# Layer-0 start of a diffusion backbone: first modulation by feature chunks between the context products, loads in another order

## The chip, the cores and the metric

One Trainium2 chip; the program runs on its 8 cores at once, each core with its own data and no exchange between them. The metric is the device time in microseconds of the slowest core for one execution.

## The reference, cut to what matters

A transformer with four layers is applied to context tokens and to latent tokens. Each layer modulates its input, projects it, mixes it by attention and by pooling, and goes on with a feed-forward part:

```python
def _trunk_layer(x, mods, attend, ...):
    sh1, sc1, g1, sh2, sc2, g2 = mods          # SiLU(cond) @ w_mod[l] + b_mod[l], split in six
    h = x * (1.0 + sc1) + sh1
    q, k, v, p = _project(h, w_in)             # columns of one matrix
    attn = attend(q, k, v)
    pool = _pool_mixer(p, w_pool, pool_scale)
    mix = jnp.concatenate([attn, pool], axis=-1) @ w_out
    x = _layer_norm(DEEPNORM_ALPHA * x + g1 * mix, ln1_g, ln1_b)
    h = x * (1.0 + sc2) + sh2
    ff = _conv_ffn(h, w_up, conv_w, conv_b, w_down)
    x = _layer_norm(DEEPNORM_ALPHA * x + g2 * ff, ln2_g, ln2_b)
    return x, k, v
```

The model width is 1024. Context tokens take the modulation of one learned vector, latent tokens that of their request. Latent queries and keys get a rotary embedding ("rope"); context ones do not. Outputs are both token sets after four layers, and the keys and values of the context tokens.

## The kernel before

**Data of a core.** Each core has two context sequences of 256 tokens (segment P, 512 columns) and one latent sequence of 1024 tokens (segment S). Activations lie feature by feature: `xT` (f32) and `hT` (bf16) are 8 chunks of 128 features by 1536 tokens. "Context chunk 3" below is chunk 3 of segment P, 256 KB in f32; a latent chunk is 512 KB. Weights pass through a ring of five slots of 128 x 4096 bf16 (1 MB); they are f32 in HBM and are cast by the DMA. `w_mod` of a layer is 12 pieces of 512 columns, `w_q` and `w_p` one piece each, `w_kv` half a piece.

**The start of layer 0.** The first modulation needs the columns for shift 1 and scale 1, which are pieces 0 to 3 of `w_mod`. `mod_piece` (L476) multiplies a piece with the condition vectors, `mod_add` adds the bias, and after piece 3 `coef_start` (L942) forms the coefficients A1 = 1 + scale and B1 = shift of all eight chunks. Only then ScalarE converts the eight context chunks from `xT` to `hT` (L750), and later the even latent chunks; VectorE converts the odd latent chunks (L1025).

**Stage a (projections).** TensorE goes through `UNITS`: four context q products of 512 columns (L527, 8 matmuls each), context k (L499) and v (L545), then latent k, q0, q1 (L499), v (L540), q2, q3 (L499), 16 matmuls each of 128x512 apart from v. Each product accumulates over all eight chunks before the next starts. It waits for all eight chunks of a segment ahead of the segment's first product. ScalarE copies the context q (L756), k (L788), and v (L796, L797), loads the exponential's table and forms the sink terms (L766), then converts latent chunks 0, 2, 4, 6 (L750). For each latent q or k ScalarE writes a copy shifted by 64 partitions (L779, two halves), VectorE multiplies with the rope tables and adds (L1012, L1014, L1017), and for k ScalarE writes two masked copies (L783). `qs` has two buffers, so the shift of a product waits for the rope two before it. VectorE waits for all three tables (`const`: `ropeC`, `ropeS`, `ecf`) ahead of its first rope.

**Stage b (attention, pooling).** 46 attention units in steps: two score matmuls (L563), the exponential on ScalarE (L807), values three steps later (L582). Between them stand the pooling products with `w_p` (L611) and, in layer 0 alone, `w_mod` pieces 4 to 11 (L490): the first at step 3, then every fourth step. Then come the out-projection with its norm (L670), the feed-forward part and its norm. Layers 1 to 3 have their modulation computed a layer ahead.

**What sets the order.** Every engine's program is written out by hand. The weights come in the order of `ring_order()`, all issued by GpSimd in one queue; a slot is the one whose piece is used up first, and the issue waits until it is. SyncE issues `vecs`, the tables and the outputs in a queue of its own. PSUM has eight banks; `claim` waits for whoever empties the bank's last product. The bank pairs of stage a are in `SLOT_OF`, the four of the context q in `HEAD_BANK`.

Of the kernel before, what the change touches and what calls it, by code (L numbers as in the profile page):

```python
# [9 lines left out]
ALU = mybir.AluOpType  # L10
# [48 lines left out]
SLOT_OF = {4: 1, 5: 3, 6: 0, 7: 2, 8: 1, 9: 0, 10: 3, 11: 2}  # L59
ROWS_OF = [[slice(64 * half + 32 * kv, 64 * half + 32 * kv + 32) for half in range(2)] for kv in range(2)]  # L60
# [84 lines left out]
def build_once(known):  # L145
# [23 lines left out]
    with ExitStack() as st:  # L169
# [62 lines left out]
        def h0_of(sg, c):  # L232
            return 'h0v' if sg == 'S' and c % 2 == 1 else 'h0'
# [71 lines left out]
        def _(e):  # L305
            def load_x(sg):
                c0, n = SEG[sg][:2]
                for c in range(8):
                    e.dma_start(out=xT[:, c, c0:c0 + n], in_=x_in[c, :, c0:c0 + n]).then_inc(x_ld[sg][c].sem, x_ld[sg][c].did(0, 16))

            def fills():
                full, filled = {}, {}
                for n, key in enumerate(ring_order()):
# [7 lines left out]
                    if key == ('q', 0):  # L321
                        load_x('P')
                    elif key == ('p', 0):
                        load_x('S')
# [5 lines left out]
            fill = fills()  # L330
            held = next(fill)
# [6 lines left out]
            def layer_loads(l):  # L338
# [14 lines left out]
                for kv in range(2):  # L353
                    e.dma_start(out=V[:, 12:14, kv, 0:64], in_=cv[l, :, :, kv * 64:kv * 64 + 64]).then_inc(S['vld'].sem, S['vld'].did(l, 16))

# [61 lines left out]
            for l in range(DEPTH):  # L417
# [4 lines left out]
                layer_loads(l)  # L422
# [38 lines left out]
        def _(e):  # L461
# [43 lines left out]
            def wait_h(l, which, sg):  # L505

                if which == 0:
                    for c in range(8):
                        e.wait_ge(S[h0_of(sg, c)].sem, S[h0_of(sg, c)].at((sg, c)))
                    return  # L510
                for tb in ((0,) if sg == 'P' else (1, 2)):
                    e.wait_ge(S['hA'].sem, S['hA'].at((l, which, tb, 7)))

            def stage_a(l):
                wq, wkv = v3(weights(('q', l)), 8), ring[rings.of(('kv', l))[0]][:, 0:2048].rearrange("p (a b) -> p a b", a=8)
                for step in range(len(UNITS)):
                    kind, c, sg = UNITS[step]
                    if step in (0, K_S):
                        wait_h(l - 1, 0 if l == 0 else 2, sg)
# [192 lines left out]
            for pc in range(4):  # L712
                mod_piece(0, pc, (0, 0, -3))
# [26 lines left out]
        def _(e):  # L740
# [3 lines left out]
            e.wait_ge(S['coef'].sem, S['coef'].at(('start', 0)))  # L744
# [7 lines left out]
            first_h('P', range(8))  # L752
# [543 lines left out]
```

## Time and profile before

| what | value |
|---|---|
| median of 3 runs | 2180.69 us |
| lowest and highest run | 2176.21 and 2433.82 us |
| the profiled execution's own time | 2179.07 us |
| its span, slowest core (core 1) | 2176.6 us |
| spans of the eight cores | 2167.7 to 2176.6 us |
| mean granted TensorE clock | 0.990 to 0.995 |
| busy: TensorE, VectorE, ScalarE, GpSimd | 93%, 65%, 50%, 37% |

The span goes from the first to the last instruction of the slowest core; the execution's own time is 2.5 us longer. Busy shares are over the whole span, and a stage is read from its own stretch. "Idle before <- X" in a row says how long the engine stood idle ahead of the instruction and what released it; "issue" there means that the profile shows no event that released it. Line numbers are those of the kernel before.

### The profile page before, as it was taken

What the parts mean: (1) busy time and instruction counts of PE and PEld (TensorE: products, weight loads), DVE (VectorE), ACT (ScalarE), POOL (GpSimd) and SP (SyncE); (2) the same over time, 40 slices, a digit from 0 to 9 for tenths busy, and PEclk for the clock granted to TensorE, in tenths of its full rate; (3) what the DMA queues carried; (4) which work ended last, traced back from release to release, by engine and by line L of the source; (5) the groups of instructions that cost most, each with busy time, mean ns of one, the idle gap of its engine ahead of it and who ended that gap; (6) DMA issues with size and microseconds to landing.
All of it is one profiled execution on the core that took longest, in us unless ns stands there. A gap on an engine that the chain in (4) does not pass through costs nothing.

```text
span 2176.6 us, 35163 instructions; the slowest of 8 cores (2167.7 to 2176.6 us)
## 1 busy us (share of the span) xinstructions
PE 2026.0 (93%) x12112; PEld 966.0 (44%) x12112; DVE 1416.7 (65%) x1723; ACT 1096.2 (50%) x1389; POOL 816.1 (37%) x741
## 2 busy tenths in 40 slices
PE   1889999999998999999999899999999899999997
PEld 0454444444444444444444444444444444444443
DVE  0475877247786787626777588743768758772677
ACT  1574744024578565304477675420447857540346
POOL 2132454114363355402454345520335435540233
PEclk9899999999999999999999999999999999999998
DMA  9891265636262045644614124464523412323303
GB/s 196 159 155 32 39 98 94 103 65 109 37 100 40 3 78 93 109 80 80 105 28 80 35 40 76 84 122 78 89 57 55 69 21 40 56 50 60 58 1 116
DMA packets 53180, 162.86 MB, mean 75 GB/s; under 512 B 25360, under 2 KB 30608, under 8 KB 38160
## 3 DMA queue, kind: packets, MB, share of 16 engines
q0 software_dynamic: 25040, 145.80, 39.1%
q1 hardware_dynamic: 27968, 14.82, 2.9%
q8 instruction: 102, 1.67, 0.3%
q14 instruction: 70, 0.57, 0.1%
HBM read 286.98 MB, written 8.39 MB: 136 GB/s over the span
## 4 chain that ended last, share of the span: by engine, by line
PE 72%; DVE 10%; issue 7%; ACT 6%; DMA 3%; POOL 2%; DVEq 0%; ACTq 0%; POOLq 0%
PE ps L499 41%; PE ps L689 11%; PE ps L670 10%; PE ps L563 2%; PE ps L611 2%; DMA ring<-w_q 2%; DVE xT L1087 2%; DVE U L1147 1%; ACT hT L868 1%; DVE xT L1105 1%; PE ps L582 1%; DMA ring<-w_dna 1%; DVE U L994 1%; PE ps L638 1%; PE ps L490 1%
## 5 line engine op out<-in xcount | busy, mean ns | idle before, releaser
L499 PE MATMUL ps<-hT,ring 128*128 128x512 bf16 x3168 | 700.7, 380 | 13.4 <-ACT hT L750 8.0
L904 ACT ACTIVATE U<-ps,vecs 128x1024 f32<-128x1024 f32 (+1 forms) x352 | 338.1, 988 | 713.7 <-PE ps L689 426.1
L384 POOL TENSOR_TENSOR U<-U 128x1024 bf16<-128x1024 f32 (+1 forms) x176 | 319.6, 1816 | 545.9 <-ACT U L909 545.3
L1147 DVE SCALAR_TENSOR_TENSOR U<-ps,vecs,U 128x1023 f32<-128x1023 f32 (+1 forms) x352 | 356.3, 1012 | 194.4 <-ACT U L904 194.3
L499 PEld LDWEIGHTS ps<-hT,ring 128*128 128x128 bf16 x3168 | 309.2, 98 | 389.4 <-issue 21.5
L1149 DVE SCALAR_TENSOR_TENSOR U<-ps,vecs,U 128x1023 f32<-128x1023 f32 (+1 forms) x352 | 357.5, 1016 | 37.4 <-DVE U L1147 0.9
L670 PE MATMUL ps<-U,ring 128*128 128x512 bf16 x1536 | 361.9, 380 | 1.3 <-issue 1.3
L689 PE MATMUL ps<-hT,ring 128*128 128x512 bf16 x1408 | 316.2, 379 | 6.2 <-DVE U L1149 3.5
L499 PE MATMUL ps<-U,ring 128*128 128x512 bf16 x1344 | 291.2, 379 | 1.8 <-DMA ring<-w_dna 1.8
L670 PEld LDWEIGHTS ps<-U,ring 128*128 128x128 bf16 x1536 | 150.3, 98 | 180.2 <-issue 4.1
L400 POOL TENSOR_TENSOR U<-xT 128x512 bf16<-128x512 f32 x96 | 122.1, 1273 | 255.2 <-DVE xT L1087 255.1
L689 PEld LDWEIGHTS ps<-hT,ring 128*128 128x128 bf16 x1408 | 135.1, 98 | 166.3 <-issue 8.4
L854 ACT ACTIVATE U<-xT 128x512 bf16<-128x512 f32 x192 | 119.6, 628 | 175.1 <-DVE xT L1087 175.1
L1163 DVE SCALAR_TENSOR_TENSOR xT<-ps,coef,xT 128x512 f32<-128x512 f32 (+1 forms) x64 | 65.1, 1017 | 217.6 <-PE ps L499 217.6
L1087 DVE SCALAR_TENSOR_TENSOR xT<-ps,coef,xT 128x512 f32<-128x512 f32 x192 | 143.1, 748 | 91.4 <-PE ps L670 88.4
L499 PEld LDWEIGHTS ps<-U,ring 128*128 128x128 bf16 x1344 | 131.1, 98 | 160.4 <-issue 3.2
L807 ACT ACTIVATE U<-ps 128x1024 bf16<-128x1024 f32 x184 | 180.6, 1025 | 14.8 <-PE ps L563 14.5
L909 ACT ACTIVATE U<-U 128x1024 f32<-128x1024 f32 (+1 forms) x176 | 147.2, 836 | 31.5 <-DVE U L1149 31.5
L392 POOL TENSOR_SCALAR xT<-xT,vecs 128x512 f32<-128x512 f32 x168 | 143.2, 855 | 19.9 <-ACT U L807 18.1
L868 ACT ACTIVATE hT<-xT,coef 128x512 bf16<-128x512 f32 x168 | 128.8, 804 | 2.1 <-DVE xT L1115 2.1
L563 PE MATMUL ps<-U,kz 128*128 128x512 bf16 x368 | 111.2, 386 | 17.5 <-ACT U L807 16.6
L372 POOL TENSOR_SCALAR_AFFINE_SELECT U<-U 128x1024 bf16<-128x1024 bf16 x56 | 76.5, 1365 | 133.1 <-ACT U L807 130.9
(92 smaller groups left out, 1584.1 us busy)
## 6 DMA issues: line engine op xcount, KB each, us to landing
ring<-w_mod POOLq DMA_DIRECT2D x48, 1024.0 KB, 10.4
ring<-w_up POOLq DMA_DIRECT2D x44, 1024.0 KB, 14.1
ring<-w_dna POOLq DMA_DIRECT2D x16, 896.0 KB, 9.9
ring<-w_out POOLq DMA_DIRECT2D x8, 1024.0 KB, 11.6
ring<-w_dnb POOLq DMA_DIRECT2D x8, 1024.0 KB, 10.2
y<-xT SPq DMA_DIRECT2D x24, 256.0 KB, 2.1
ring<-w_q POOLq DMA_DIRECT2D x4, 1024.0 KB, 11.0
xT<-x_in POOLq DMA_DIRECT2D x8, 512.0 KB, 36.6
```

What stands on the lines that cost most here:

```text
L384: e.tensor_tensor(out=mT[:, j % HALF, c0:c0 + n], in0=a_buf[:, 0:n], in1=g_buf[:, 0:n], op=ALU.mult).then_inc(S['gated'].sem, S['gated'].d ...
L499: ins = e.matmul(ps[:, 2 * s + h, :], lhs(k), rhs(k, c0 + h * 512, c0 + (h + 1) * 512), start=k == 0, stop=k == k_n - 1)
L563: ins = e.matmul(ps[:, 2 * s + kv, :], kz[kv][:, kb * 128:(kb + 1) * 128], qT[:, :, qb * 128:(qb + 1) * 128], start=True, stop=True)
L670: ins = e.matmul(ps[:, bk, :], w[:, k, (dc % 4) * 128:(dc % 4 + 1) * 128], rhs, start=k == 0, stop=k == 7)
L689: ins = e.matmul(ps[:, bk, :], w[:, k, o + jj * 128:o + jj * 128 + 128], hT[:, k, 0:512], start=k == 0, stop=k == 7)
L807: e.activation(PT[n % 4], flat(s), AF.Exp, scale=SCALE).then_inc(S['expd'].sem, S['expd'].did((l, n)))
L868: e.activation(hT[:, c, c0:c0 + 512], xv, AF.Identity, bias=cf(par, kB, cond, c), scale=cf(par, kA, cond, c)).then_inc(S['hA'].sem, S['hA' ...
L904: e.activation(buf[:, 0:w], src, AF.Identity, bias=vecs[:, cbc + ch:cbc + ch + 1], scale=vecs[:, cwc + ch:cwc + ch + 1]).then_inc(S['ida'] ...
L909: e.activation(g_buf[:, 0:w], g_buf[:, 0:w], AF.Silu).then_inc(S['silu'].sem, S['silu'].did((l, j, sg)))
L1087: e.scalar_tensor_tensor(out=xv, in0=ps[:, bank(('prod',) + k)[0], :], scalar=cf(l % 2, K_G1P if which == 1 else K_G2P, cond, dc), in1=xv, ...
L1147: e.scalar_tensor_tensor(out=tv[:, :, 1:L], in0=sv[:, :, 0:L - 1], scalar=vecs[:, c_0:c_0 + 1], in1=tv[:, :, 1:L], op0=ALU.mult, op1=ALU.a ...
L1149: e.scalar_tensor_tensor(out=tv[:, :, 0:L - 1], in0=sv[:, :, 1:L], scalar=vecs[:, c_2:c_2 + 1], in1=tv[:, :, 0:L - 1], op0=ALU.mult, op1=A ...
```

## The change

- **Columns of `w_mod`.** For layer 0 the host deals the first 2048 columns anew: piece i now holds the shift and the scale of chunks 2i and 2i + 1.
- **Rounds.** After piece i, VectorE forms A1 and B1 of these two chunks (`coef_start(i)`), ScalarE converts context chunk 2i and VectorE context chunk 2i + 1, and TensorE does a round, `first_context(i)`: those two chunks' share of the four q products, of k and of v, all kept open in seven banks. The modulation uses bank 3 in every round.
- **Latent products.** `first_latent` does k and q0 by turns over chunks 0 to 3, waiting for each chunk by itself, then q1 and q2 the same way, then chunks 4 to 7 of k, q0, q1, q2 one after the other, then v and q3 whole. ScalarE converts latent chunk 0 ahead of the q copies, chunk 2 ahead of the k copies, and 4 and 6 where all four were before.
- **Loads.** `w_q` and `w_kv` now stand behind `w_mod` piece 0, and the context chunks are spread as 2, 2 and 4 (`X_BEFORE`). `w_p` waits for latent chunk 4, not 5. The tables wait for latent chunk 3, not for `w_mod` piece 3. The layer's small loads (`w_pool`, cached k and v) and the identity go ahead of `w_mod` piece 4, behind `w_p`.
- Layers 1 to 3 keep their code.

```diff
+FIRST_HEAD_BANK = (0, 1, 4, 5)
+FIRST_SLOT_OF = {4: 1, 5: 3, 6: 0, 7: 2, 8: 1, 9: 0, 10: 3, 11: 2}
+X_BEFORE = {('q', 0): [('P', 0), ('P', 1)], ('mod', 0, 2): [('P', 2), ('P', 3)], ('mod', 0, 3): [('P', c) for c in range(4, 8)], ('p', 0): [('S', c) for c in range(8)]}
...
-            for pc in range(4):
-                yield ('mod', 0, pc)
+            yield ('mod', 0, 0)
             for l in range(DEPTH):
                 for w in ('q', 'kv', 'p'):
+                    if l == 0 and w == 'p':
+                        for pc in range(1, 4):
+                            yield ('mod', 0, pc)
                     yield (w, l)
...
+                    for sg, c in X_BEFORE.get(key, ()):
+                        c0, width = SEG[sg][:2]
+                        e.dma_start(out=xT[:, c, c0:c0 + width], in_=x_in[c, :, c0:c0 + width]).then_inc(x_ld[sg][c].sem, x_ld[sg][c].did(0, 16))
+                    if key == ('p', 0):
+                        e.wait_ge(x_ld['S'][4].sem, x_ld['S'][4].at(0))
+                    if key == ('mod', 0, 4):
+                        layer_loads(0)
                         e.dma_start(out=identb[:], in_=ident_d).then_inc(S['constb'].sem, S['constb'].did('ident', 16))
-                        e.wait_ge(x_ld['S'][5].sem, x_ld['S'][5].at(0))
...
-            e.wait_ge(r_ld[3].sem, r_ld[3].at(('mod', 0, 3)))
+            e.wait_ge(x_ld['S'][3].sem, x_ld['S'][3].at(0))
             for dst, src in ((ropeC[:], ropeC_d), (ropeS[:], ropeS_d), (ecf[:], ecf_d)):
...
+            def first_context(i):
+                wq = v3(weights(('q', 0)), 8)
+                for k in (2 * i, 2 * i + 1):
+                    wait_h0('P', k)
+                for c in range(4):
+                    if i == 0:
+                        claim(('proj', 0, c), [FIRST_HEAD_BANK[c]])
+                    for k in (2 * i, 2 * i + 1):
+                        ins = e.matmul(ps[:, FIRST_HEAD_BANK[c], :], wq[:, k, c * 128:(c + 1) * 128], hT[:, k, 0:512], start=k == 0, stop=k == 7)
+                    if i == 3:
+                        ins.then_inc(S['proj'].sem, S['proj'].did((0, c)))
...
+            def first_latent(wq, wkv):
...
+                for pair in ((K_S, K_S + 1), (K_S + 2, Q_S3 - 1)):
+                    for k in range(4):
+                        for step in pair:
+                            part(step, [k])
+                for step in (K_S, K_S + 1, K_S + 2, Q_S3 - 1):
+                    part(step, list(range(4, 8)))
...
             for pc in range(4):
-                mod_piece(0, pc, (0, 0, -3))
+                mod_piece(0, pc, (0, 0, -3), 3)
+                first_context(pc)
...
-            first_h('P', range(8))
+            for i in range(4):
+                e.wait_ge(S['coef'].sem, S['coef'].at(('start', i)))
+                first_h('P', [2 * i])
...
+                    if l == 0 and n in (0, K_P):
+                        first_h('S', [0 if n == 0 else 2])
...
-                        first_h('S', range(0, 8, 2))
+                        first_h('S', (4, 6))
...
             for pc in range(4):
                 mod_add(0, pc)
-            coef_start()
+                coef_start(pc)
+                e.wait_ge(S['coef'].sem, S['coef'].at(('start', pc)))
+                first_h('P', 2 * pc + 1)
```

TensorE's rows at the start of the program, before. L490 is a w_mod piece's product (32 matmuls each), L527 the context q, L499 a context k or a latent q or k, L545 the context v, L540 the latent v, L563 the scores.

```order
L490 MATMUL ps<-scT,ring 128x2 x128
L527 MATMUL ps<-hT,ring 128x512 x32
L499 MATMUL ps<-hT,ring 128x512 x8
L545 MATMUL ps<-ring,hT 128x256 x32
L499 MATMUL ps<-hT,ring 128x512 x48
L540 MATMUL ps<-ring,hT 128x128 x64
L499 MATMUL ps<-hT,ring 128x512 x32
L563 MATMUL ps<-U,kz 128x512 x4
```

All of the modulation stood ahead of all context products. The same place now, from the third of the four rounds on (L493 is the w_mod product, L523, L531 and L537 the context q, k and v, L553 and L568 the latent products):

```order
L493 MATMUL ps<-scT,ring 128x2 x32
L523 MATMUL ps<-hT,ring 128x512 x8
L531 MATMUL ps<-hT,ring 128x512 x2
L537 MATMUL ps<-ring,hT 128x256 x8
L493 MATMUL ps<-scT,ring 128x2 x32
L523 MATMUL ps<-hT,ring 128x512 x8
L531 MATMUL ps<-hT,ring 128x512 x2
L537 MATMUL ps<-ring,hT 128x256 x8
L553 MATMUL ps<-hT,ring 128x512 x64
L568 MATMUL ps<-ring,hT 128x128 x64
L553 MATMUL ps<-hT,ring 128x512 x16
```

A round is 8 + 2 matmuls of 512 columns and 8 of 256; behind the last mod product only one round stands ahead of the latent products. v of the latent tokens now comes after k, q0, q1 and q2 (64 matmuls), q3 after it.

GpSimd's loads at the start of the program, before (L309 is x, L328 a ring piece, L325 the identity, L342, L349 and L354 the layer's small loads):

```order
L328 DMA ring<-w_mod 128x4096 x4
L309 DMA xT<-x_in 128x512 x8
L328 DMA ring<-w_q 128x4096
L328 DMA ring<-w_kv 128x2048
L309 DMA xT<-x_in 128x1024 x8
L325 DMA identb<-ident 128x128
L328 DMA ring<-w_p 128x4096
L328 DMA ring<-w_mod 128x4096 x2
L342 DMA wpool<-w_pool 128x512
L349 DMA kz<-ck 32x256 x4
L352 MEMSET U 128x28
L354 DMA U<-cv 128x2x64 x2
```

And now, from w_q on (L330 is a ring piece, L323 x, L341, L348 and L353 the small loads, L328 the identity):

```order
L330 DMA ring<-w_q 128x4096
L330 DMA ring<-w_kv 128x2048
L330 DMA ring<-w_mod 128x4096
L323 DMA xT<-x_in 128x512 x2
L330 DMA ring<-w_mod 128x4096
L323 DMA xT<-x_in 128x512 x4
L330 DMA ring<-w_mod 128x4096
L323 DMA xT<-x_in 128x1024 x8
L330 DMA ring<-w_p 128x4096
L341 DMA wpool<-w_pool 128x512
L348 DMA kz<-ck 32x256 x4
L351 MEMSET U 128x28
```

w_q and w_kv moved ahead of three w_mod pieces, the context x moved between them, and the small loads moved ahead of the next two w_mod pieces.

## Rows read from the trace of the kernel before

**Rows 1.** The page's first line.
```profile
span 2176.6 us, 35163 instructions; the slowest of 8 cores (2167.7 to 2176.6 us)
```

**Rows 2.** Waits of TensorE, 0 to 100 us: total us, times, longest.
```profile
PE ps L490 <- DMA ring<-w_mod: 30.3, 4, 13.4
```

**Rows 3.** Timeline, first modulation: start us, us, engine, line, count, idle before.
```profile
13.37 0.99 PE L490 MATMUL ps<-scT,ring 128*128 128x2 bf16 x32 [13.37 <-DMA ring<-w_mod]
...
33.25 0.99 PE L490 MATMUL ps<-scT,ring 128*128 128x2 bf16 x32 [5.47 <-DMA ring<-w_mod]
...
34.91 0.16 DVE L946 COPY coef<-modsT 128x8 f32<-128x8 f32 x1
35.23 5.08 ACT L750 ACTIVATE hT<-xT,coef 128x512 bf16<-128x512 f32 x7 [28.06 <-DVE coef L946]
```

**Rows 4.** Timeline, context products and latent chunks.
```profile
50.01 9.08 PE L527 MATMUL ps<-hT,ring 128*128 128x512 bf16 x32 [15.77 <-issue]
...
53.68 0.59 ACT L756 CAST U<-ps 128x512 bf16<-128x512 f32 x1 [11.87 <-PE ps L527]
...
56.50 0.81 DVE L1025 TENSOR_SCALAR hT<-xT,coef 128x1024 bf16<-128x1024 f32 x1 [21.42 <-DMA xT<-x_in]
...
60.98 1.26 ACT L788 ACTIVATE kz<-ps,kmask 128x512 bf16<-128x512 f32 x2 [1.20 <-PE ps L499]
...
64.41 1.01 ACT L796 COPY U<-ps 128x1024 f32<-128x1024 f32 x1 [2.17 <-PE ps L545]
...
64.86 0.81 DVE L1025 TENSOR_SCALAR hT<-xT,coef 128x1024 bf16<-128x1024 f32 x1 [1.81 <-DMA xT<-x_in]
...
65.93 1.28 ACT L766 ACT_TABLE_LOAD   x1
...
67.36 4.62 ACT L750 ACTIVATE hT<-xT,coef 128x1024 bf16<-128x1024 f32 x4
...
72.33 13.31 PE L499 MATMUL ps<-hT,ring 128*128 128x512 bf16 x48 [8.01 <-ACT hT L750]
```

**Rows 5.** DMA queues, 38 to 42 us: packets, MB, share of 16 engines.
```profile
q0 software_dynamic: 111, 0.56, 68.2%
q1 hardware_dynamic: 106, 0.39, 33.6%
```

**Rows 6.** DMA queues, 42 to 46 us.
```profile
q0 software_dynamic: 68, 0.51, 74.3%
q1 hardware_dynamic: 66, 0.25, 24.3%
```

**Rows 7.** Timeline, latent k to the fourth step of stage b.
```profile
78.83 2.04 ACT L779 COPY U<-ps 64x1024 f32<-64x1024 f32 x2 [6.86 <-PE ps L499]
80.97 1.22 DVE L1012 TENSOR_TENSOR U<-ps,ropeCs 128x1024 f32<-128x1024 f32 x1 [15.30 <-ACT U L779]
...
84.75 2.19 ACT L783 ACTIVATE kz<-U,kmask 128x1024 bf16<-128x1024 f32 x2 [0.42 <-DVE U L1017]
...
96.83 1.89 PE L611 MATMUL ps<-hT,ring 128*128 128x512 bf16 x8
...
98.33 1.94 ACT L807 ACTIVATE U<-ps 128x1024 bf16<-128x1024 f32 x2
...
101.19 0.95 PE L490 MATMUL ps<-scT,ring 128*128 128x2 bf16 x32
```

**Rows 8.** Windows: us, busy of PE, PEld, DVE, ACT, POOL, PEclk, DMA share, GB/s.
```profile
76.00:78.00 2.00, 2.00 (x6) 0.76 (x5) 0.00 (x0) 0.00 (x0) 0.00 (x0) 0.50 1.16 169
90.00:100.00 10.00, 9.21 (x43) 3.84 (x41) 7.98 (x8) 6.01 (x7) 1.11 (x2) 1.00 0.09 16
```

**Rows 9.** DMA issues up to 100 us: count, KB each, median us to landing.
```profile
wpool<-w_pool POOLq DMA_DIRECT2D x1, 128.0 KB, 23.6
...
ropeCs<-ropeC SPq DMA_DIRECT2D x1, 512.0 KB, 12.5
...
ecfs<-ecf SPq DMA_DIRECT2D x1, 96.0 KB, 18.6
```

More of the change, by code:

```diff
@@ L232, in h0_of @@
         def h0_of(sg, c):
-            return 'h0v' if sg == 'S' and c % 2 == 1 else 'h0'
+            return 'h0v' if c % 2 == 1 else 'h0'
         cur[0] = 6144
@@ L305, in _ @@
         def _(e):
[L306 to L309, printed above, removed]
             def fills():
@@ L354, in layer_loads @@
                     e.dma_start(out=V[:, 12:14, kv, 0:64], in_=cv[l, :, :, kv * 64:kv * 64 + 64]).then_inc(S['vld'].sem, S['vld'].did(l, 16))
+            fill = fills()
+            held = next(fill)
             def borders(l):
@@ L505, in wait_h, with wait_h0 @@
             def wait_h(l, which, sg):
[L507 to L510, printed above, removed]
                 for tb in ((0,) if sg == 'P' else (1, 2)):
                     e.wait_ge(S['hA'].sem, S['hA'].at((l, which, tb, 7)))
+            def wait_h0(sg, c):
+                e.wait_ge(S[h0_of(sg, c)].sem, S[h0_of(sg, c)].at((sg, c)))
+            def first_context(i):
[9 more added lines that the diff above has]
+                        ins.then_inc(S['proj'].sem, S['proj'].did((0, c)))
+                wkv = weights(('kv', 0))[:, 0:2048].rearrange("p (a b) -> p a b", a=8)
+                if i == 0:
+                    claim(('proj', 0, K_P), [2])
+                    claim(('proj', 0, V_P), [6, 7])
+                for k in (2 * i, 2 * i + 1):
+                    ins = e.matmul(ps[:, 2, :], wkv[:, k, 0:128], hT[:, k, 0:512], start=k == 0, stop=k == 7)
+                if i == 3:
+                    ins.then_inc(S['proj'].sem, S['proj'].did((0, K_P)))
+                o = flat(3).rearrange("p (a b) -> p a b", a=4)
+                for t in range(4):
+                    for k in (2 * i, 2 * i + 1):
+                        ins = e.matmul(o[:, t, :], hT[:, k, t * 128:(t + 1) * 128], wkv[:, k, 0:256], start=k == 0 and t % 2 == 0, stop=k == 7 and t % 2 == 1, skip_group_check=True)
+                if i == 3:
+                    ins.then_inc(S['proj'].sem, S['proj'].did((0, V_P)))
@@ new lines, in first_latent, with lhs, part @@
+            def first_latent(wq, wkv):
+                def lhs(step, k):
+                    kind, c = UNITS[step][:2]
+                    return wkv[:, k, 0:128] if kind == 'k' else wq[:, k, c * 128:(c + 1) * 128]
+                def part(step, ks):
+                    s = FIRST_SLOT_OF[step]
+                    if ks[0] == 0:
+                        claim(('proj', 0, step), [2 * s, 2 * s + 1])
+                    for k in ks:
+                        wait_h0('S', k)
+                        for h in range(2):
+                            ins = e.matmul(ps[:, 2 * s + h, :], lhs(step, k), hT[:, k, 512 + h * 512:1024 + h * 512], start=k == 0, stop=k == 7)
+                    if ks[-1] == 7:
+                        ins.then_inc(S['proj'].sem, S['proj'].did((0, step)))
+                for pair in ((K_S, K_S + 1), (K_S + 2, Q_S3 - 1)):
[4 more added lines that the diff above has]
+                    part(step, list(range(4, 8)))
+                s = FIRST_SLOT_OF[V_S]
+                claim(('proj', 0, V_S), [2 * s, 2 * s + 1])
+                o = flat(s).rearrange("p (a b) -> p a b", a=8)
+                for t in range(8):
+                    for k in range(8):
+                        ins = e.matmul(o[:, t, :], hT[:, k, 512 + t * 128:640 + t * 128], wkv[:, k, 128:256], start=k == 0, stop=k == 7)
+                ins.then_inc(S['proj'].sem, S['proj'].did((0, V_S)))
+                part(Q_S3, list(range(8)))
@@ L1242, in _run @@
     w_in, w_out, w_up, w_down = f(inputs['w_in']), f(inputs['w_out']), f(inputs['w_up']), f(inputs['w_down'])
+    w_mod = f(inputs['w_mod']).copy()
+    w_mod[0, :, 0:2048] = w_mod[0, :, np.concatenate([np.arange(a * 1024 + i * 256, a * 1024 + i * 256 + 256) for i in range(4) for a in range(2)])].T
     pairs = [h for cc in range(4) for h in (cc, cc + 4)]
```

41 lines of the change are left out of this document (22 added, 19 removed).

## The prediction

> **What bounds the kernel now.** I read the page first: the span is 2176.6 us [rows 1], and TensorE is busy for nearly all of it except in the first of the page's forty slices. The change touches only the first layer's start, so the question is what ends last there. TensorE's waits up to 100 us answer it: four waits on w_mod pieces, 30.3 us in all [rows 2]. The timeline shows the pattern. The first piece is used at 13.37 us and the fourth at 33.25 us [rows 3]. Then follow 15.8 us without any product before the first context product at 50.01 us, and 8.0 us before the first latent product at 72.33 us [rows 3, 4]. The first of these is a wait for bytes: w_q stands behind all four pieces and the context x. The second is a wait for ScalarE, though every latent chunk was on chip by 64.86 us: ScalarE begins the even latent chunks only at 67.36 us, behind the copies of the context products, and the product waits for all eight. So from 0 to 65 us the transfers set the pace, and most of TensorE's products come only afterwards. The change puts products under the transfers and leaves the bytes as they are.
>
> **1. The bytes, in the new order.** A full w_mod piece takes (33.25 - 13.37) / 3 = 6.63 us [rows 3], w_kv half of it, 3.3. The latent chunks 1 and 7 are taken up at 56.50 and 64.86 us, six chunks apart: 1.39 us for 512 KB, so 0.70 for a context chunk [rows 4]. Ahead of the last w_mod piece there will now stand all context chunks, w_q and w_kv: 13.37 + 8 x 0.70 + 4 x 6.63 + 3.3 = 48.8 us. The latent chunks follow at 1.39 us each: chunk 3 at 54.4, chunk 7 at 59.9 if nothing else moved. But the rope tables (1.1 MB, the worth of 2.2 chunks) are now held until chunk 3 has landed. In the two stretches of before where the tables ran beside the other queue, each queue moved as many packets as the other: 111 against 106 while the other brought chunks and the first of a weight, 68 against 66 beside a weight, where the tables got 24.3% of the engines' time [rows 5, 6]. With such sharing the chunks and most of the tables end together near 54.4 + 6.2 x 1.39 = 63. The same sum for before ends 2.0 us short of its 64.86, so I add that: chunk 7 at about 64.5, the tables' rest behind it under w_p at a quarter of the time, all tables at about 69.5.
> The page "DMA: Bandwidth & Descriptors" of the Trainium skill says in "Queues, rings and completion order" that a DMA engine goes round between the queues it has work for, a packet at a time; the equal packet counts agree. By that rule small packets beside large ones get little, which is the first rival below.
>
> **2. The context products.** After the last piece the chain to ScalarE's first conversion is 35.23 - 33.25 = 1.98 us, one conversion 5.08 / 7 = 0.73 [rows 3]; VectorE does the other chunk beside it. So the last round starts at 51.5. A round is ten matmuls of 512 columns and eight of 256. At full clock a 512 one takes (1.89 - 0.38) / 7 = 0.216 us [rows 7], the round 3.0; at the half clock 0.427 and 6.0. After an idle stretch the engine was slow at first: in the 9.08 us of the 32 context products some 10 ran at half rate, and at 72.33 some 13, with a granted clock of 0.50 from 76 to 78 us [rows 4, 8]. That is 2.1 to 2.9 us of loss per start. The last round ends at 51.5 + 3.0 + 2.5 = 57.0. The earlier rounds have 7.5 to 9.5 us until the next piece, against 0.99 + 1.75 + 6.0 = 8.7 even at the half clock; they are hidden, at worst 1 us late in the middle. The 12 extra small VectorE operations of the rounds (0.16 us each as the last one of before [rows 3], 1.9 in all) lie under the loads too: nothing.
>
> **3. The latent products.** The first 32 matmuls (four products, chunks 0 to 3) run 57.0 to 63.9. Their banks come free in time: ScalarE does chunk 0 (4.62 / 4 = 1.16), four copies behind the products to 55.7, chunk 2 to 56.8, the K copies (1.26) to 58.1, the V copies (1.01 + 0.59) to 59.8, the table and sink (1.5) to 61.3 and chunks 4 and 6 to 63.7 [rows 4]. K needs chunk 7: 64.5 + 0.81 + 0.1 = 65.4, and ends at T = 66.0. Before, it ended at 78.7, where ScalarE's first shift starts [rows 7].
>
> **4. From K to the first exponential.** Each shift is 2.04 us, a rope three operations of 1.22 = 3.7, the masked K copies 2.19 [rows 7]. From T: shift K 2.1, rope K 5.8, rope q0 9.5; masked copies 8.0, shift q1 10.1, rope q1 13.8, V copy and shift q2 13.1 beside it, shift q3 (waits for rope q1's buffer) 15.8. TensorE is done with V and q3 at T + 12.4 and waits. The first exponential is at T + 15.8 = 81.8 if the tables are there by T + 2.1, else at tables + 13.7. With 69.5 that is 83.2. Before, it was at 98.33, 19.6 after K [rows 7], because the four q and k products came one whole after the other. Gain 98.33 - 83.2 = 15.1 us; I take 15.0. The best end is T = 65.6 and tables in time, 81.4, gain 16.9. The worst: the tables take from first issue to last landing what they took before, 1.1 + 18.6 [rows 9], after 54.4: 74.1, exponential at 87.8, gain 10.5.
>
> **5. What waits next.** From the first exponential on all engines have the old order, so the shift should be kept to the end. It needs the ring in time. w_p stands behind chunk 7: 64.5 + 6.6 + 1 = 72.1. The small loads (pooling weights, cached K and V, identity: 0.29 of a piece in bytes, small rows) now stand ahead of w_mod piece 4; I give them 3 us (1.9 by bytes as the low bound, the 23.6 us from issue to landing of before as the high one [rows 9], which held two whole pieces in front of them). Piece 4 then lands at 81.7. Its matmuls came 2.9 us after the first exponential [rows 7], so now at 86.1: 4.4 us to spare. The pieces behind it have more, since the queue no longer runs dry as it did between 90 and 100 us (DMA share 0.09) [rows 8]: w_q's slot comes free at 78.4 with piece 5 still queued. The stores of context K and V queue behind the tables on SyncE; nobody needs them before the up-projection.
>
> **The sum.** 2179.07 us (profiled execution; span 2176.6) - 15.0 = 2164.1. The median of before is 1.6 higher. I say 2165.
>
> **Rivals.** (a) *The tables become the bound.* As in 4's worst end: VectorE has all chunks but waits, q's banks come free later, gain 10.5: 2169. For it: the tables needed 18.6 us before, and beside a weight they get a quarter. Against: half of their time will run beside chunks with equal packets.
> (b) *TensorE stays at half clock.* With each round cut by a wait for a piece the engine might never rise before the latent part: 51.5 + 6.0 + 32 x 0.427 + 8 x 0.427 = 74.6 for K, exponential at 90.4, gain 7.9: 2172. Against it: both starts of before rose after 10 to 13 matmuls, and here 50 follow without a gap. "TensorE: Matmul & The Clock Gate" of the Trainium skill, section "HAM oscillation", warns against just this cutting of products by waits for data, each burst starting slow; rows 4 agree for a single start.
> (c) *The loads bound the attention stage too.* Then only the 9 us in which the queue ran dry can be won: 2171. For it: eight full w_mod pieces are still to come in that stage. Against: of the waits of TensorE on w_mod all four lie before 34 us [rows 2, 3].
> (d) *Slower: the small loads hold piece 4.* If they take the 23.6 us themselves, piece 4 lands at 72.1 + 23.6 + 6.6 = 102.3, and TensorE stands at its matmuls from 86.1, with scores, values and pooling products queued behind: +16.2, so 1.2 us slower than before, 2181. It decides from a landing later than 101.1. For it only the figure; against it, most of that figure was two other pieces (13.3).
>
> **Chances.** Forecast 0.63 (own range 2161 to 2168), (a) 0.16, (b) 0.08, (c) 0.10, (d) 0.03. The range for 8 in 10: down to the gain of 16.9 from the lowest run, 2176.2 - 16.9 = 2159; up to (b) plus the 4 us by which runs differ, 2176. About 2% is what a measurement of this kernel can tell from no change, 43.6 us: more than all the idle time ahead of 96 us could well give back, so faster 0.01; same 0.97; slower 0.02 for (d) in a form worse than worked out.
>
> **What the new profile must show.** Four rounds of mod and context products, the last mod matmuls near 48.8 us; the first latent product at 57, after no long wait; the first rope near 69.5; the first exponential near 83 and the out-projection 15 us earlier; the wait on w_mod in the attention stage still none. Wrong would be: a VectorE wait on a table beyond 70 us (a), a granted clock of 0.50 from 57 to 64 us (b), new waits on w_mod after the first exponential (c, d), or an early start whose lead is smaller at the out-projection than at the first exponential.

## The result and the profile after

| | before | changed |
|---|---|---|
| median of all runs | 2178.20 us (21 runs) | 2168.11 us (21 runs) |
| lowest run | 2175.11 | 2166.14 |
| ratio, runs over 1.5% slower left out, 95% interval | | 0.9964 (0.9953 to 0.9974) |

The changed kernel is 10 us shorter by the medians, and 8 us (6 to 10) by the ratio. Forecast were 2165 and a gain of 15: the direction and the range held, the gain came out at about two thirds. In some executions of either kernel the cores of one die run at a lower clock and the time is longer; the profiled execution of the changed kernel, 2187.1 us with 0.970 to 0.982 on one die, is the only such one in the ratio (without it 0.9956, a gain of 9.6), so the rows below are of core 5, on the other die, with a span of 2161.7 us.

The waits of TensorE up to 100 us (what it waited for, us in total, times, longest):

```profile
PE ps L493 <- DMA ring<-w_mod: 20.8, 3, 13.2
PE ps L523 <- DMA ring<-w_q: 7.6, 1, 7.6
PE ps L523 <- ACT hT L810: 4.4, 2, 2.3
PE ps L671 <- DVE U L1086: 2.9, 1, 2.9
```

The wait on w_mod fell from the 30.3 us of [rows 2]. Of the two long idle stretches of [rows 4], the 15.77 us ahead of the context products became 7.6 on w_q and 4.4 on ScalarE's conversions, and the 8.01 us ahead of the latent products are gone. A new wait of 2.9 us stands ahead of the first pooling product (L671), on VectorE's rope (L1086). The timeline of the same core:

```profile
21.79 3.57 PE L523 MATMUL ps<-hT,ring 128*128 128x512 bf16 x8 [7.63 <-DMA ring<-w_q]
...
34.16 3.36 PE L523 MATMUL ps<-hT,ring 128*128 128x512 bf16 x8 [2.04 <-ACT hT L810]
...
41.78 1.89 PE L523 MATMUL ps<-hT,ring 128*128 128x512 bf16 x8 [2.04 <-DVE hT L1020]
...
48.98 0.99 PE L493 MATMUL ps<-scT,ring 128*128 128x2 bf16 x32 [4.01 <-DMA ring<-w_mod]
...
52.31 3.57 PE L523 MATMUL ps<-hT,ring 128*128 128x512 bf16 x8 [2.34 <-ACT hT L810]
...
57.96 13.98 PE L553 MATMUL ps<-hT,ring 128*128 128x512 bf16 x64
...
63.17 0.81 DVE L1020 TENSOR_SCALAR hT<-xT,coef 128x1024 bf16<-128x1024 f32 x1 [4.09 <-DMA xT<-x_in]
...
66.85 4.10 ACT L843 COPY U<-ps 64x1024 f32<-64x1024 f32 x4 [2.79 <-PE ps L553]
...
72.15 1.22 DVE L1086 TENSOR_TENSOR U<-ps,ropeCs 128x1024 f32<-128x1024 f32 x1 [8.17 <-DMA ecfs<-ecf]
...
85.93 3.57 PE L671 MATMUL ps<-hT,ring 128*128 128x512 bf16 x8 [2.92 <-DVE U L1086]
86.53 1.94 ACT L871 ACTIVATE U<-ps 128x1024 bf16<-128x1024 f32 x2
...
91.46 0.98 PE L493 MATMUL ps<-scT,ring 128*128 128x2 bf16 x32
...
166.91 7.00 PE L730 MATMUL ps<-U,ring 128*128 128x512 bf16 x24 [0.25 <-issue]
```

Read it against [rows 3, 4, 7]. The last w_mod piece is used at 48.98 us (forecast 48.8), the latent products start at 57.96 without a wait (57.0) and run through, 64 matmuls in 13.98 us, so the latent k, which is done with the 40th of them, does not wait for chunk 7, taken up at 63.17. The first shift starts at 66.85 (66.0). Then VectorE, done with its chunk at about 64, stands 8.17 us, until the last of the three tables has landed: the first rope is at 72.15, not 69.5. The first exponential follows at 86.53 (83.2) and step 3's w_mod product at 91.46.

The table follows the lead through the program. It has means over the eight cores of one profiled execution each (start of the first instruction of each kind, us). For the changed kernel it is the execution of experiment 11.

| kernel | first rope | first exponential | w_mod product of step 3 | out-projection | span |
|---|---|---|---|---|---|
| before | 80.4 | 97.7 | 100.5 | 178.1 | 2172.1 |
| changed | 72.9 | 87.2 | 91.4 | 167.2 | 2162.3 |
| lead (before rounding) | 7.5 | 10.5 | 9.2 | 10.8 | 9.8 |

The lead at step 3 is still there at the end, 2 ms later, to within 1 us. What is missing from the forecast's 15 us is lost before step 3.

### The profile page after: what moved, and what is told of

It reads as the page before. It is cut to its first block, busy times and chain, and to the rows that moved or that the text cites. A ratio compares the mean times of both kernels' runs of the same rounds, so it can differ in the third digit from the quotient of the medians.

```text
span 2185.4 us, 35221 instructions; the slowest of 8 cores (2161.7 to 2185.4 us)
## 1 busy us (share of the span) xinstructions
PE 2060.5 (94%) x12112; PEld 976.1 (45%) x12112; DVE 1423.5 (65%) x1739; ACT 1094.6 (50%) x1385; POOL 814.4 (37%) x741
## 4 chain that ended last, share of the span: by engine, by line
PE 72%; DVE 10%; issue 6%; ACT 5%; DMA 4%; POOL 2%; DVEq 0%; ACTq 0%; SPq 0%; POOLq 0%
PE ps L502 40%; PE ps L749 12%; PE ps L730 11%; PE ps L671 2%; PE ps L623 2%; DVE xT L1159 1%; PE ps L642 1%; DVE U L1068 1%; ACT hT L932 1%; PE ps L698 1%; DMA ring<-w_dna 1%; DMA ring<-w_mod 1%; DVE xT L1177 1%; PE ps L493 1%; DVE U L1219 1%
## 5 line engine op out<-in xcount | busy, mean ns | idle before, releaser
L502 PE MATMUL ps<-hT,ring 128*128 128x512 bf16 x3080 | 680.4, 380 | 4.4 <-DVE U L1221 2.7
L502 PEld LDWEIGHTS ps<-hT,ring 128*128 128x128 bf16 x3080 | 300.8, 98 | 369.2 <-issue 14.4
L730 PE MATMUL ps<-U,ring 128*128 128x512 bf16 x1536 | 371.3, 388 | 1.2 <-issue 1.1
L749 PE MATMUL ps<-hT,ring 128*128 128x512 bf16 x1408 | 320.0, 382 | 5.2 <-DVE xT L1235 2.7
L502 PE MATMUL ps<-U,ring 128*128 128x512 bf16 x1344 | 291.2, 379 | 1.8 <-DMA ring<-w_dna 1.8
L749 PEld LDWEIGHTS ps<-hT,ring 128*128 128x128 bf16 x1408 | 136.1, 98 | 167.9 <-issue 19.1
L871 ACT ACTIVATE U<-ps 128x1024 bf16<-128x1024 f32 x184 | 181.1, 1025 | 15.8 <-PE ps L623 14.4
L623 PE MATMUL ps<-U,kz 128*128 128x512 bf16 x368 | 116.0, 401 | 15.5 <-ACT U L871 14.4
## 6 DMA issues: line engine op xcount, KB each, us to landing
ring<-w_mod POOLq DMA_DIRECT2D x48, 1024.0 KB, 10.4
ring<-w_out POOLq DMA_DIRECT2D x8, 1024.0 KB, 10.4
ring<-w_dnb POOLq DMA_DIRECT2D x8, 1024.0 KB, 10.5
```

Of the source, the lines that this page charges most:

```text
L502: ins = e.matmul(ps[:, 2 * s + h, :], lhs(k), rhs(k, c0 + h * 512, c0 + (h + 1) * 512), start=k == 0, stop=k == k_n - 1)
L623: ins = e.matmul(ps[:, 2 * s + kv, :], kz[kv][:, kb * 128:(kb + 1) * 128], qT[:, :, qb * 128:(qb + 1) * 128], start=True, stop=True)
L730: ins = e.matmul(ps[:, bk, :], w[:, k, (dc % 4) * 128:(dc % 4 + 1) * 128], rhs, start=k == 0, stop=k == 7)
L749: ins = e.matmul(ps[:, bk, :], w[:, k, o + jj * 128:o + jj * 128 + 128], hT[:, k, 0:512], start=k == 0, stop=k == 7)
L871: e.activation(PT[n % 4], flat(s), AF.Exp, scale=SCALE).then_inc(S['expd'].sem, S['expd'].did((l, n)))
```

## The experiments

Eleven kernels ran, each in 5 rounds with the kernel before: experiments 1 to 4 on one chip, the others, the changed kernel again among them, on a second. The last two columns are means over eight cores of one profiled execution, as above.

| run | median, us | ratio to before (95% interval) | first rope | step 3 |
|---|---|---|---|---|
| changed kernel, again | 2168.04 | 0.9930 (0.9903 to 0.9957) | 72.9 | 91.4 |
| tables early | 2165.20 | 0.9928 (0.9900 to 0.9956) | 69.6 | 87.9 |
| tables late | 2184.49 | 1.0013 (0.9984 to 1.0043) | 73.9 | 92.1 |
| rounds behind | 2171.67 | 0.9954 (0.9930 to 0.9978) | 75.4 | 93.8 |
| filler in stage b | 2167.32 | 0.9941 (0.9916 to 0.9965) | 73.1 | 91.3 |
| latent products whole | 2171.18 | 0.9964 (0.9948 to 0.9981) | 73.4 | 93.9 |
| no tables | 2164.72 | 0.9930 (0.9902 to 0.9957) | 68.6 | 86.9 |
| two tables | 2168.33 | 0.9955 (0.9937 to 0.9972) | 71.5 | 90.2 |
| latent part alone | 2169.16 | 0.9954 (0.9937 to 0.9972) | 75.4 | 93.9 |
| early tables, filler | 2164.96 | 0.9907 (0.9872 to 0.9943) | 70.2 | 88.6 |
| small loads behind | 2170.20 | 0.9939 (0.9910 to 0.9968) | 73.8 | 92.0 |

The intervals of the ratios are 7 to 15 us wide, so differences of 1 or 2 us between two of these kernels are read from the traces. The median of the late tables is out of line with its trace: the profiled execution took 2169.5 us and the lowest 2168.05, and these are used.

**1. Tables early.**

```diff
-            e.wait_ge(x_ld['S'][3].sem, x_ld['S'][3].at(0))
+            e.wait_ge(r_ld[0].sem, r_ld[0].at(('mod', 0, 3)))
```

> Theory T (the rope tables, landing about 72 us, hold the first rope and with it the first exponential; the rest of the change works as summed): the tables are issued when w_mod piece 3 lands (about 49 us), move beside the latent chunks and are there before 63; chunk 7 is taken up at about 65 as in before; latent k ends near 67.5, the first rope starts 2.1 us later at 69.6 instead of 72.2, the first exponential comes near 83.5 instead of 86.5. Time 2165 against 2168 of the changed kernel. Rival R1 (the tables are no bound; the lead is lost to the half clock or later): first exponential stays at 86 to 87, time 2168. Rival R2 (the bytes decide: tables ahead delay chunk 7 by as much as they gain): latent k ends 3 us later, at 70, exponential at 86, time 2168.

The tables moved beside the chunks; the third landed at 62.1 us on core 5. The rope then waits for ScalarE's shift, no longer for a table (core 5):

```profile
66.74 5.77 PE L553 MATMUL ps<-hT,ring 128*128 128x512 bf16 x26 [0.52 <-DVE hT L1020]
67.43 4.10 ACT L843 COPY U<-ps 64x1024 f32<-64x1024 f32 x4 [3.06 <-PE ps L553]
69.57 1.23 DVE L1086 TENSOR_TENSOR U<-ps,ropeCs 128x1024 f32<-128x1024 f32 x1 [2.97 <-ACT U L843]
...
83.95 1.02 ACT L871 ACTIVATE U<-ps 128x1024 bf16<-128x1024 f32 x1
```

First rope 69.6 (forecast 69.6), exponential 83.95 (83.5), median 2165.2 (2165): theory T holds to half a microsecond. R2 falls: chunk 7 came 2.6 us later (65.76 against 63.17), but latent k only 0.6 us on core 5 and 0.9 in the mean. The tables' place cost the change 3 us.

**2. Tables late.**

```diff
-            e.wait_ge(x_ld['S'][3].sem, x_ld['S'][3].at(0))
+            e.wait_ge(x_ld['S'][7].sem, x_ld['S'][7].at(0))
```

> Theory T: issued when latent chunk 7 has landed (about 63 us), the tables move under w_p, where they get a quarter of the time, and need 17 us: there at 80 instead of 72, the first exponential at 94 instead of 86.5, time 2168 + 7.5 = 2175.5. Rival R1 (no bound): time stays within 1 us of 2168. A weaker form of T: with the chunks no longer sharing, chunk 7 lands 1 us earlier, which changes nothing.

T's direction stands and its number is wrong: issued 6 us later, the tables landed 1 us later in the mean, and the time is 2168 to 2169.5 us where T had 2175.5; rival R1, which had no change of the time beyond 1 us, fits the time nearly as well. The DMA queues of core 5 show why (packets, MB, share of 16 engines), first 64 to 68 us, then 68 to 72:

```profile
q0 software_dynamic: 126, 0.36, 59.9%
q1 hardware_dynamic: 106, 0.42, 34.0%
```

```profile
q1 hardware_dynamic: 613, 0.87, 76.0%
q0 software_dynamic: 611, 0.16, 40.1%
```

Once both have work, the queues move one packet for one: 89 against 91 from 66 to 68 us. Beside w_p the tables crawl, 15 packets from 64 to 66 us. When the small loads stand in the other queue, with 611 packets for 0.16 MB, the queue of the tables, behind which the stores of the context K and V stand, gets 0.87 MB through in the same 4 us. My 80 us had taken the quarter share to the end.

**3. Rounds behind.** The loads stay as in the change; all four rounds follow the last w_mod piece.

```diff
                 mod_piece(0, pc, (0, 0, -3), 3)
+            for pc in range(4):
                 first_context(pc)
```

> The four rounds of context products are moved behind the last w_mod piece, with all loads in the new order. Theory T: three rounds of 3.0 us come out from under the loads, the first latent product starts near 67 instead of 58, latent k ends near 74.5 instead of 66.8, the first exponential near 90 instead of 86.5 (of the 9 us some 5 are hidden by the tables' wait). Time 2168 + 3.5 = 2171.5. Rival R3 (the order of loads gives the gain, rounds nothing): 2168. Rival R4 (the rounds give all of the gain): 2178.

First rope 75.4, exponential 89.8 and median 2171.7 are near theory T's 2171.5, but its 67 us for the first latent product is not: it came at 63.84 on core 5. The four rounds follow the last piece without a wait, since three of them had their chunks converted long before. With the loads in this order, putting the rounds under them gives 3.5 us by the medians and 2.4 at step 3; R3 and R4 fall.

**4. Filler in stage b.** In the profiled execution of the changed kernel the first pooling product takes 3.57 us for eight matmuls on core 5, against 1.89 in [rows 7], at a granted clock of 0.50. Cores 2, 3, 4 and 6 of the same execution ran it in 1.89 us.

```diff
                 claim(('score', l, n), [2 * s, 2 * s + 1])
+                if (l, n) == (0, 1):
+                    for _ in range(14):
+                        e.matmul(ps[:, 2, :], ones[:], hT[:, 0, 0:512], start=True, stop=True)
```

> Fourteen matmuls of 512 columns into the bank of score 1 (overwritten by that score; output unchanged) fill 3 us of the stretch in which TensorE waits at the start of stage b. Rival C (the half clock after that wait costs 2 us, as the 3.57 us of the first pooling product against 1.89 in before suggests): the first pooling product takes 1.9 us, the w_mod product of step 3 comes at 89.5 instead of 91.5, and the time falls to 2166. If the half clock there is given back in stage b anyway, where ScalarE sets the end: step 3 earlier, time still 2168. If filling does not hold the clock: nothing moves.

The product and its surroundings on core 5:

```profile
87.36 1.89 PE L674 MATMUL ps<-hT,ring 128*128 128x512 bf16 x8
87.86 1.94 ACT L874 ACTIVATE U<-ps 128x1024 bf16<-128x1024 f32 x2
...
91.76 0.94 PE L493 MATMUL ps<-scT,ring 128*128 128x2 bf16 x32
```

Now the product takes 1.89 us on all eight cores, and still step 3 comes 3.8 us after the exponential in the mean, against 4.1, at 91.3, and the time moves by 0.7 us. Rival C, which had 2 us, falls: the half clock costs step 3 a microsecond on the few cores that have it through the whole product (4.9 us after the exponential on core 5, row at 91.46 above, against 3.9 in these rows), and 0.3 us in the mean, because TensorE waits for VectorE and ScalarE anyway.

**5. Latent products whole.**

```diff
-                for pair in ((K_S, K_S + 1), (K_S + 2, Q_S3 - 1)):
-                    for k in range(4):
-                        for step in pair:
-                            part(step, [k])
+                for k in range(8):
+                    wait_h0('S', k)
                 for step in (K_S, K_S + 1, K_S + 2, Q_S3 - 1):
-                    part(step, list(range(4, 8)))
+                    part(step, list(range(8)))
```

> The changed kernel, but the latent k, q0, q1, q2 are each done whole after all eight chunks are there. Theory U: from the first rope on, VectorE's chain sets the start of stage b (18.3 us from the first rope to the w_mod product of step 3 in three of four kernels so far), and the first rope is held by the tables at 73. Latent k then ends near 70 instead of 66.8 and its shift near 72, still ahead of the tables: first rope 73 to 74, time 2168 to 2169. Rival: each us of latent k counts (the tables' wait is a coincidence): 3 us later, 2171.

A miss for theory U. The first rope came at 73.4 as it said, but step 3 at 93.9 and the time at 2171.2, the rival's number. TensorE's rows of core 1:

```profile
64.58 16.87 PE L553 MATMUL ps<-hT,ring 128*128 128x512 bf16 x64 [6.96 <-DVE hT L1018]
...
88.32 1.03 PE L621 MATMUL ps<-U,kz 128*128 128x512 bf16 x4
```

After 7 us of idling it starts again at the half clock (granted 0.50 from 65 to 69 us) and is through with the projections only at 88.3, against 82 on core 5 of the changed kernel. So VectorE's chain is the only bound behind the first rope only while TensorE has done half of the products ahead of the last chunks. How much of the 3 us is the later start and how much the half clock, this run does not separate.

**6. No tables.** The loads of both rope tables are left out and the tables filled with constants; the outputs' rope values are left out by that, all instructions of the rope stay.

```diff
-            for dst, src in ((ropeC[:], ropeC_d), (ropeS[:], ropeS_d), (ecf[:], ecf_d)):
+            for dst, src in ((ecf[:], ecf_d),):
...
+            e.memset(ropeC[:], 1.0).then_inc(S['rtab'].sem, S['rtab'].did('C'))
+            e.memset(ropeS[:], 0.0).then_inc(S['rtab'].sem, S['rtab'].did('S'))
```

> The changed kernel without the loads of the two large rope tables; they are filled with constants on chip, so the rope's values are left out, its work is not. Theory U: 1 MB less ahead, chunk 7 lands 1 to 2 us earlier, latent k ends at 66, first rope at 68, step 3's w_mod product at 86.5 instead of 91.5, time 2163.5; that is 1.5 us below the kernel with early tables (2165.2), which so had nearly all that the tables cost. Rival R2 (bytes decide, the wait does not): 1 MB is worth 3 us, 2165.

First rope 68.6, step 3 at 86.9, median 2164.7, half a microsecond below the kernel with early tables (1 us at step 3). The time alone would fit rival R2's 2165 as well as theory U's 2163.5. The trace decides: ScalarE's first shift, the end of latent k, did not move (66.5 against 66.6 in the mean), while the first rope came 4.3 us earlier, so it is the wait that counts. This is the floor for anything done to the tables; loading them early reaches nearly all of it.

**7. Two tables.** The third table signals a semaphore of its own, and only the pooling waits for it.

```diff
-                    e.wait_ge(S['const'].sem, S['const'].at('all'))
+                    e.wait_ge(S['const'].sem, S['const'].at('rope'))
...
+                        if l == 0:
+                            e.wait_ge(S['ecft'].sem, S['ecft'].at('rope'))
```

> The changed kernel, but the rope waits for its two tables alone; the third (edge factors of the pooling, 96 KB, last in the queue, landing 2 us behind them) is waited for where the pooling sums use it. Theory U: first rope 2 us earlier, 71 instead of 73, time 2166. Rival: the second table lands with the third (same packets): nothing, 2168.

The first rope moved 1.4 us forward (forecast 2), 71.5 against 72.9, and step 3 by 1.2, to 90.2. The median did not follow (2168.3 against 2168.0, forecast 2166); a gain of 1 us can't be told from none here. In the trace the 96 KB of edge factors held the rope for over a microsecond.

**8. Latent part alone.** The kernel before with `first_latent` and ScalarE's new order of the latent chunks, without rounds, loads as before.

```diff
+                    if l == 0 and step == K_S:
+                        first_latent(wq, wkv)
+                        break
...
+                    if l == 0 and n in (0, K_P):
+                        first_h('S', [0 if n == 0 else 2])
...
-                        first_h('S', range(0, 8, 2))
+                        first_h('S', (4, 6))
```

> The kernel before with one part of the change: the latent products by chunks in the new order, and latent chunks 0 and 2 converted ahead of ScalarE's copies. No rounds, loads as before. Theory V (this part and the rounds each shorten the same stretch): the first 32 latent matmuls run behind the context products from 64.3 to 71.2, latent k ends at 72.9 instead of 78.7, first rope 75 instead of 80.8, step 3's w_mod product 93.4 instead of 100.7, time 2178 - 7 = 2171. Rival (the rounds are needed for any gain): 2177 to 2178.

Core 5, latent products, first shift and first rope:

```profile
63.62 13.98 PE L530 MATMUL ps<-hT,ring 128*128 128x512 bf16 x64
...
72.51 4.10 ACT L819 COPY U<-ps 64x1024 f32<-64x1024 f32 x4 [3.33 <-PE ps L530]
74.65 1.23 DVE L1052 TENSOR_TENSOR U<-ps,ropeCs 128x1024 f32<-128x1024 f32 x1 [8.71 <-ACT U L819]
```

2169.2 us: this one part, with the old loads, brings about 8 us, all but 1 of what the whole change brings by the medians, or all but 2.5 by the traces' step 3 (93.9 against 91.4). First rope and step 3 came 0.4 and 0.5 us later than theory V had them, and the time 2 us below its 2171. Beside experiment 3, in which the new loads without rounds under them take 2171.7 us, it also says that the rounds and the new loads together bring only 1 to 2.5 us as the tables lie here.

**9. Early tables and filler.** As in 1, and 16 idle matmuls ahead of the last w_mod piece.

```diff
+                if (l, pc) == (0, 3):
+                    claim(('mod', l, pc), [bk])
+                    for _ in range(16):
+                        e.matmul(ps[:, bk, :], ones[:], hT[:, 0, 0:512], start=True, stop=True)
```

> Early tables as in the first experiment, and 16 idle matmuls of 512 columns into the modulation's bank ahead of the last w_mod piece (overwritten by its product; output unchanged), so that TensorE is busy from the third round up to that piece. Theory W (the last round runs at the half clock in 3.57 us for its eight q matmuls because TensorE idles 4 us before the piece; but latent k waits for chunk 7 by 0.5 to 0.9 us, so this costs next to nothing): last round faster by up to 2.6 us, latent products start near 55.5, wait longer for chunk 7, first rope at 69.3 instead of 69.7, time 2164 to 2165. Rival (the half clock of the last round is part of the missing gain): first rope at 67.5, time 2162.5.

Core 5, the last round and the latent products:

```profile
52.42 1.89 PE L527 MATMUL ps<-hT,ring 128*128 128x512 bf16 x8 [2.34 <-ACT hT L814]
...
65.49 0.59 PE L557 MATMUL ps<-hT,ring 128*128 128x512 bf16 x2 [1.46 <-ACT hT L814]
66.88 5.34 PE L557 MATMUL ps<-hT,ring 128*128 128x512 bf16 x24 [0.80 <-DVE hT L1024]
```

On core 5 the last round ran at full clock, the latent products began 2.4 us earlier than in experiment 1, and TensorE waited for chunks 6 and 7 instead; its first rope came at 69.70, against 69.57 there. So on this core latent k is bound by the last chunk's landing, as theory W says. The other cores test less: only one of them ran the last round at full clock, and on cores 0, 1, 2, 3 and 7, where the third round before had been slow, the idle matmuls held up the last w_mod product to 50.9 to 52.0 us. In the mean the first rope came 0.6 us later than in experiment 1, not 0.4 earlier, and the time, 2165.0, is the same.

**10. Small loads behind.**

```diff
                     if key == ('mod', 0, 4):
-                        layer_loads(0)
...
-                if l > 0:
-                    layer_loads(l)
+                layer_loads(l)
```

> The changed kernel with the layer's small loads behind w_mod pieces 4 and 5 again (the identity stays ahead of them). Rival d of the prediction: if the small loads held piece 4, it is used earlier now and the time falls below 2168. Theory: no wait on w_mod exists after the first exponential, so nothing moves there. A second effect: the tables' last packets, which in the changed kernel finish beside the small loads' small packets with most of the time for themselves, now have pieces of w_mod beside them and land later, by up to 3 us: first rope 73 to 76, time 2168 to 2171.

First rope 73.8 and step 3 at 92.0, 0.9 and 0.6 us later, median 2170.2. TensorE has no wait on w_mod behind the first exponential with either order, so rival d falls. The small effect on the tables has the expected sign, but 1 us is within what the runs scatter.

**11. The changed kernel again.**

> The changed kernel itself, beside the others on one chip: 2168.

2168.04 us, the same as in the first measurement, 2168.11.

## Why the prediction was right, and where it was off

- **The bound (the transfers up to 65 us, TensorE's work behind them, ScalarE's late latent chunks): right.** The latent part alone gives 8 us, rounds behind the loads instead of under them cost 3.5. That so much lies in the latent part, and so little in rounds and loads, no term of the sum says.
- **1, the bytes in the new order: right for w_mod and x, wrong for the tables.** The last piece came at 48.98 (48.8), chunk 7 was taken up at 63.17 (64.5). The step that failed is the landing of the tables, 69.5: the first rope came at 72.9 in the mean. Part 1 read the packet counts of [rows 5, 6], and then summed bytes. It also cited the rule of the page "DMA: Bandwidth & Descriptors" of the Trainium skill that the queues take turns packet by packet, and these rows agree with it (179 against 174). The queues of the changed kernel, core 5, at 58 to 62, 62 to 66 and 66 to 70 us:

```profile
q0 software_dynamic: 174, 0.63, 53.7%
q1 hardware_dynamic: 179, 0.68, 48.8%
```

```profile
q0 software_dynamic: 72, 0.54, 80.5%
q1 hardware_dynamic: 79, 0.29, 19.8%
```

```profile
q0 software_dynamic: 98, 0.52, 82.3%
q1 hardware_dynamic: 101, 0.12, 16.7%
```

By 66 us 0.97 of the tables' 1.15 MB had moved, so by bytes they were nearly there. By packets they were not. With the tables early their queue moved this between 50 and 62 us:

```profile
q1 hardware_dynamic: 432, 1.15, 27.2%
```

That is 432 packets for three tables, 144 for each if they have as many; in the same 12 us the trace has 128 packets between 512 bytes and 2 KB, one for each row of the 96 KB table. In the changed kernel 179 + 79 = 258 had gone by 66 us and 359 by 70. Two tables are 288 packets, so the rest is nearly all the third one's small packets, each waiting its turn behind a packet of w_p. The landings of core 5 say the same. The second table was issued at 54.99 us and the third at 56.06:

```profile
ropeSs<-ropeS SPq DMA_DIRECT2D x1, 512.0 KB, 15.0
ecfs<-ecf SPq DMA_DIRECT2D x1, 96.0 KB, 15.9
```

The second landed at 70.0, half a microsecond behind the forecast, the third at 72.0, and VectorE's wait names it: the row at 72.15 us. So for the two large tables the sum of bytes was near; what it had too small is the third, 0.1 MB by its bytes. Summed by packets, after the fact, it comes out near: 179 by 62 us, and the other 253 at the 20 to 25 in a microsecond that these rows show beside w_p take 10 to 13 us more, to 72 to 75.
- **2, the rounds: right.** The last round started at 52.31 (51.5) and was slow for nearly all of its matmuls, a loss of 2.65 us where I had 2.5; the latent products started at 57.96 (57.0). The second and third rounds stayed ahead of the next piece to within a microsecond. In the changed kernel the tables come later than anything this microsecond could move.
- **3, latent k: the number near, by luck, and the mechanism not.** The shift started at 66.6 in the mean against 66.0. But the forecast let k wait for chunk 7, at 64.5. Chunk 7 was taken up at 63.2 in the mean, and in both profiled executions of the changed kernel, on every core, TensorE runs from the first latent product through k without a wait: 57.96 us and 40 matmuls of 0.218 us make 66.7. The bound was TensorE's late start, 1 us behind the forecast's; the early chunk made up for nothing. Only with the tables early does chunk 7 (65.76) hold latent k, by 0.52 us in the row of experiment 1.
- **4, from the rope to the first exponential: 13.7 forecast, 14.4 measured** (72.15 to 86.53); ScalarE's shift of q1 waits for the masked copies and VectorE for it. A term off by 0.7 us.
- **5, "from the first exponential on the shift is kept": right for the 2 ms behind step 3, off by 1.3 us ahead of it.** From the exponential to step 3 it took 2.8 us before and 4.1 now. The half clock is 0.3 of it (experiment 4). For the other 1.0 there is no experiment of its own, but the traces bear this out: the last rope now starts 1.9 us after the exponential (88.41 against 86.53 on core 5), where it started 0.5 us after it, and the values of step 3 need the two banks that this rope empties. Wherever the first pooling product ran at full clock, in the changed kernel and with the filler, the values started 0.46 to 0.55 us after the first operation of that rope had ended; in the kernel before, 0.8 to 0.9 us after it, behind the scores.
- **The sum.** The forecast starts from core 1's exponential, 98.33, and the mean over the cores is 97.7, so 0.6 of its gain is the choice of the core. 15.1 - 0.6 - 3.4 (tables) - 0.7 = 10.4 at the exponential, where 10.5 was measured; less 1.3 it is 9.1 at step 3, and the mean spans differ by 9.8. Where the last 0.7 comes back is not shown.
- **Rivals.** (a) came for the most part: the tables were the bound, 72.9 between the forecast's 69.5 and the 74.1 of its worst end. The first exponential, 87.2, is nearer to (a)'s 87.8 than to the forecast's 83.2, and the time of 2168.1 nearer to its 2169 than to 2165, at the upper end of the forecast's own 2161 to 2168. Experiment 1 prices it at 3 us. (b) did not come: core 5 was slow in the first, second and last round (3.57, 3.36 and 3.57 us for eight matmuls, 1.89 in the third) and at full clock in the latent products, 64 in 13.98 us. The rule of "TensorE: Matmul & The Clock Gate" of the Trainium skill, that each piece of work cut off by a wait starts slow, was borne out in these three rounds and not in the third, and in work that had time to spare. (c) and (d) did not come: no wait on w_mod behind the first exponential.

## What to carry to other kernels

When two DMA queues run side by side, count packets as well as bytes. Here a 96 KB load with as many rows as a 512 KB one took as many turns, 20 to 25 in a microsecond beside weights that are cast and 150 beside other small loads. When loads are put in order of need, the last thing that the next engine waits for is the whole condition, here three tables behind one semaphore, of which the rope uses two; ask of each load what is queued beside it at the time it is issued. And before building the whole, run each part alone: splitting the latent products by chunks, some 40 lines, brought 8 of the 10 us. The best kernel of this study that leaves nothing out is the change with its tables issued when the last of the four w_mod pieces lands, at 49 us: 2165.2 us against 2168 and 2178. The idle matmuls of experiment 9 add nothing that can be told from it.

## What was unexpected in the hardware's behaviour

The third table's time from issue to landing (KB, us) on core 5, first in the changed kernel, issued at 56.06 us, then with late tables, issued at 61.97:

```profile
ecfs<-ecf SPq DMA_DIRECT2D x1, 96.0 KB, 15.9
```

```profile
ecfs<-ecf SPq DMA_DIRECT2D x1, 96.0 KB, 11.6
```

Six microseconds of delay at the issue were 1.6 at the landing. And the clock after a wait is not settled by the wait. The first pooling product of core 5 ran at the half clock behind 2.92 us of waiting in the changed kernel (3.57 us, above), and at full clock behind 2.91 us with the tables early:

```profile
83.34 1.89 PE L671 MATMUL ps<-hT,ring 128*128 128x512 bf16 x8 [2.91 <-DVE U L1086]
```

Within one execution of the changed kernel, behind the same 2.73 us, it was nearly as slow on core 0 and at full clock on core 6:

```profile
86.67 3.36 PE L671 MATMUL ps<-hT,ring 128*128 128x512 bf16 x8 [2.73 <-DVE U L1086]
```

```profile
86.99 1.89 PE L671 MATMUL ps<-hT,ring 128*128 128x512 bf16 x8 [2.73 <-DVE U L1086]
```
